# In the latent-attention stage GpSimd, not VectorE, subtracts the low parts of the projection weights

## Chip, cores and metric

One Trainium2 chip, 8 cores, one program on each. The metric is the device time of the slowest core in microseconds (us). Names: PE is TensorE (PEld its weight load), DVE is VectorE, ACT is ScalarE, POOL is GpSimd, SP issues DMAs; SPq is its queue.

## What is computed

One layer on x (2048 tokens, 1024 features): one input projection feeds three branches, latent attention (8 heads, causal softmax), stick-breaking attention (8 heads) and cross-attention into 256 memory tokens (4 heads). Cut to what matters here:

```python
proj = x @ w_in
(c_q, c_kv, k_rope, gate_a, q_b, k_b, v_b, gate_b, q_m, gate_m) = jnp.split(proj, IN_OFFSETS, axis=-1)
q_a = (_rms_norm(c_q, q_a_gain) @ w_q_b).reshape(b, s, MLA_HEADS, MLA_NOPE + MLA_ROPE)
kv_a = (_rms_norm(c_kv, kv_a_gain) @ w_kv_b).reshape(b, s, MLA_HEADS, MLA_NOPE + MLA_V)
...
s = jnp.where(k_pos <= q_pos, scores * scale, jnp.finfo(jnp.float32).min)
w = jax.nn.softmax(s, axis=-1)
o_a = jnp.einsum('bhqk,bkhd->bqhd', w, v_a)          # per block of 128 queries
y_a = (o_a.reshape(b, s, MLA_WIDTH) * jax.nn.silu(gate_a)) @ w_branch_mla
```

The three gates, the stick-breaking queries `q_b` and the memory queries `q_m` are plain columns of `x @ w_in`. They are the projection work spoken of below.

## The kernel before

Each core owns every eighth query (256 of 2048) and computes keys and values of all tokens itself. float32 operands are split into a high part (a copy to fp32r) and a low part (raw minus high), so a product is three matmuls: high*high, high*low, low*high. The stages follow each other with a barrier between them: keys and values of all tokens; latents and queries; latent attention (`attend`, soft=True); stick-breaking attention (`attend`, soft=False); branch products, merge and output.

**The fill.** Inside `attend` PE also works on a `Projection`: 20 jobs in this stage (12 gate blocks, 4 of `q_b`, 4 of `q_m`), each 24 matmuls of 128x256 cut into 4 parts. `schedule` (L725) spreads the parts over the steps by fixed weights; two jobs (`PRE`) run ahead of the first step. Job j uses weight unit j. Units lie in a ring (`Units`, L633) of two raw tiles and two high/low pairs. When job j has ended, in the order of each engine: ACT reads the result out of PSUM (`read_job`, L1035) and makes the high part of unit j+2 (`high`, L670); DVE makes its low part (`low`, L676: a TENSOR_TENSOR of 128x1024, raw minus high, both in SBUF), which PE waits for before job j+2 and SP before it loads unit j+4 into the raw tile (`load`, L664). Units 0 and 1 are split by DVE in the stage before.

**The passes.** `attend` runs passes h = 0 to 8 of 10 steps (0 to 9). Pass h computes the scores of head h (steps 0, 3, 6) and the second half of head h-1: PE turns its weights 128x128 at a time (`turn`, L936, steps 0 to 7), ACT makes the high part of the turned block (L1019), DVE its low part from PSUM (L1121), PE multiplies by v two steps later (`times_v`, L953). The turn of a step also waits for the low part of two steps before. On DVE, in program order, a step is: L1121; the fill's low part if a job ended (L676); at steps 1, 4, 7 the scores from PSUM to SBUF with their maximum (L1094), at step 4 also a 128x1 maximum of two (L1098) and after each of the last two the negated maximum (L1103), which ACT's exponential (L1011) waits for; at steps 3 to 6 a quarter of the next head's keys (`split_k`, L1081: 128x512, raw minus high, both in SBUF); L1133 at step 8 copies the turned inverses out of PSUM, L1140 at step 9 adds output halves. Jobs end in pass:step 0:4, 0:8, 1:2, 1:8, 2:4, 3:0, 3:6, 4:2, 4:8, 5:4, 6:0, 6:6, 7:2, 7:8, 8:3, 8:5, 8:7 and after 8 (jobs 2, 3, and so on up to 19).

POOL in this stage splits v for each head, once per pass (`split_v`: a conversion L1191 and a TENSOR_TENSOR of 128x1024 L1193, for every second head after a DMA of v), and scales the output at the end of the pass (L1213). SP issues, in program order, the fill's loads by `fill_ends`, and the keys of head h+2 at step 6 (`load_k`, L861), which waits until the last quarter of the key split has been done. So a wait of SP for a low part also holds every later load.

Of the kernel before, what the change touches and what calls it, by code (L numbers as in the profile page):

```python
# [35 lines left out]
QL, KVL, ROPE, NOPE, VD, H = 256, 128, 32, 64, 64, 8  # L36
# [21 lines left out]
def as_f32(ap):  # L58
    return ap.bitcast(F32)
# [685 lines left out]
PRE = 2  # L745
# [5 lines left out]
STEPS = PAIRS + LAG  # L751
# [15 lines left out]
def attend(nc, soft, kT, kpT, v, q_hi, q_lo, q_raw, mask_in, ident, k_raw, v_raw, v_here, after_k, after_v, spare,  # L767
# [20 lines left out]
    with Scope(nc) as c:  # L788
# [22 lines left out]
        fill = project(c, n)  # L811
# [7 lines left out]
        v_high, v_low = c.sem(n + "v_high"), c.sem(n + "v_low")  # L819
# [7 lines left out]
        gated = c.sem(n + "gated")  # L827
# [4 lines left out]
        def k_cols(i):  # L832

            q = i if soft else (i + 2) % KQ
            return slice(q * CH, (q + 1) * CH)

        fill_parts, fill_ends = fill.schedule((H + 1) * STEPS + 1)

        def own_rows(h):

            return slice(0, HD) if h % 2 == 0 else slice(HD, P)

        def w_cols(s):
            t, key = SEG[s]
            return slice(t * WIDE + key, t * WIDE + key + WIDE)

        def turn_part(t, i):

            return t if ORDER[i] < PAIRS // 2 else t[:, :, P:]

        def steps():
            for h in range(H + 1):
                for step in range(STEPS):
                    yield h, step, h * STEPS + step
# [220 lines left out]
        @block.vector  # L1075
        def _(dve):
            def split_k(h, i):
                u, cols = h % KBUF, k_cols(i)
                dve.wait_ge(k_high, KQ * h + i + 1)
                if soft:  # L1080
                    dve.tensor_tensor(k_lo[u][:, cols], k_raw[:, cols], as_f32(k_hi[u][:, cols]), ALU.subtract  # L1081
                                      ).then_inc(k_low, 1)
                else:
                    dve.tensor_tensor(k_hi[u][HD:, cols], k_raw[HD:, cols], as_f32(k_hi[u][HD:, cols]), ALU.subtract
                                      ).then_inc(k_low, 1)

            def to_sbuf(h, s):

                sc, u = 3 * h + s, h % 2
                if h >= 2 and s == 0:  # L1090
                    dve.wait_ge(turned, ITEMS * (h - 1))
                    dve.wait_ge(exp_done, 2 * (h - 1))
                dve.wait_ge(scored, sc + 1)
                dve.tensor_scalar(w[u][:, w_cols(s)], sps[sc % 2][:], 1.0, None, ALU.mult, ALU.max,  # L1094
                                  accum_out=stat[:, u, TOP + s:TOP + s + 1]).then_inc(freed, 1)
                dve.wait_ge(freed, sc + 1)
                if s == 1:
                    dve.tensor_tensor(stat[:, u, TOP_B:TOP_B + 1], stat[:, u, TOP:TOP + 1],  # L1098
                                      stat[:, u, TOP + 1:TOP + 2], ALU.max).then_inc(top_done, 1)
                    dve.wait_ge(top_done, h + 1)  # L1100
                if s:
                    t, top = SEG[s][0], TOP_B if s == 1 else TOP + s
                    dve.tensor_scalar(stat[:, u, NEG + t:NEG + t + 1], stat[:, u, top:top + 1], -scale, None, ALU.mult  # L1103
                                      ).then_inc(neg_done, 1)

            def scan(h, s):

                sc = 3 * h + s
                t, key = SEG[s]
                at = t * (WIDE + 1) + key  # L1110
                dve.wait_ge(freed, sc + 1)
                if s == 1:
                    dve.wait_ge(scanned, sc)
                row = keep[:, at:at + WIDE][:, ::-1]
                dve.tensor_tensor_scan(row, row, row, keep[:, at + WIDE:at + WIDE + 1], ALU.mult, ALU.bypass  # L1115
                                       ).then_inc(scanned, 1)

            def low(h, i):
                at, bank = PAIRS * h + i, tps[(ITEMS * h + i) % 2]
                dve.wait_ge(turn_high, at + 1)  # L1120
                dve.tensor_tensor(turn_part(wT_lo[:, at % WT], i), turn_part(bank[:], i),  # L1121
                                  as_f32(turn_part(wT_hi[:, at % WT], i)), ALU.subtract).then_inc(turn_low, 1)

            def invert(h):
                dve.wait_ge(exp_done, 2 * (h + 1))
                dve.reciprocal(stat[:, h % 2, INV:INV + 2], stat[:, h % 2, SUM:SUM + 2]).then_inc(inverted, 1)

            def copy_inverse(h):
                rows, at = own_rows(h), ITEMS * h + PAIRS
                dve.wait_ge(turned, at + 1)  # L1130
                if h:
                    dve.wait_ge(gated, h)
                dve.tensor_copy(inv_rows[rows], tps[at % 2][rows, 0]).then_inc(turn_low, 1)  # L1133

            def add_halves(h):
                rows = own_rows(h)
                dve.wait_ge(other_done, h + 1)
                if h:
                    dve.wait_ge(gated, h)
                dve.tensor_tensor(o_sum[rows], ops[rows, 0:NQ], o_other[rows], ALU.add).then_inc(summed, 1)  # L1140

            for i in range(KQ):
                split_k(0, i)
            fill.low(dve, fill.w.RING)
            if not soft:
                dve.wait_ge(q_high, 1)
                dve.tensor_tensor(q_lo[:], q_raw, as_f32(q_hi[:]), ALU.subtract).then_inc(q_low, 1)
                for t in range(QT):
                    one = (t + 1) * WIDE + t + t * WIDE
                    dve.memset(keep[:, one:one + 1], 1.0).then_inc(ones_set, 1)  # L1150
                dve.wait_ge(ones_set, QT)
            for j in range(1, PRE):
                fill.low(dve, j + fill.w.RING)
            for h, step, g in steps():
                if h and step < PAIRS:
                    low(h - 1, step)
                for j in fill_ends[g]:
                    fill.low(dve, j + fill.w.RING)
                if h < H:
                    if soft and step in (1, 4, 7):  # L1160
                        to_sbuf(h, step // 3)
                    if not soft and step in (2, 5, 8):
                        scan(h, step // 3)
                    if not soft and (h, step) == (0, 9):
                        dve.wait_ge(sig_done, 1)
                        dve.tensor_tensor(gates, gates, sig, ALU.mult).then_inc(gates_done, 1)
                    if K_STEP <= step < K_STEP + KQ and h + 1 < H:
                        split_k(h + 1, step - K_STEP)
                if h and soft:
                    if step == 3:  # L1170
                        invert(h - 1)
                    if step == PAIRS:
                        copy_inverse(h - 1)
                if h and step == STEPS - 1:
                    add_halves(h - 1)
            for j in fill_ends[-1]:
                fill.low(dve, j + fill.w.RING)

        @block.gpsimd
        def _(pool):  # L1180
# [22 lines left out]
            def output(h):  # L1203

                rows, blk = own_rows(h), (0 if soft else 4) + h // 2
                pool.wait_ge(summed, h + 1)
                if soft:
                    pool.wait_ge(turn_low, ITEMS * (h + 1))
                    by = inv_rows[rows]
                else:  # L1210
                    pool.wait_ge(gates_done, 1)
                    by = gates[rows, blk]
                pool.tensor_tensor(og[rows, blk], o_sum[rows], by, ALU.mult).then_inc(gated, 1)  # L1213

            for h in range(H + 1):
                if h >= 2:
                    pool.wait_ge(gated, h - 1)
                if h < H:
                    split_v(h)
                    if not soft:  # L1220
                        for s in range(3):
                            weigh(h, s)
                if h == 0 and not soft:
                    pool.wait_ge(gates_done, 1)
                    pool.tensor_tensor(og[:, 0:4], og[:, 0:4], gates[:, 0:4], ALU.mult).then_inc(sig_done, 1)
                if h:
                    pool.wait_ge(v_low, min(h + 1, H))
                    if not soft:
                        pool.wait_ge(weighted, 3 * min(h + 1, H))
                        pool.wait_ge(sig_done, 2)  # L1230
                    output(h - 1)


def finish(nc, w_last, ring, q_mem, og, gates_mem, merge_gates, m_raw, m_hi, m_lo, late, x_own, ln, ident, out):
# [572 lines left out]
```

## Time and profile before

| | us |
|---|---|
| median of 3 runs | 834.51 (830.49 to 835.77) |
| profiled execution, span of the slowest core (6) | 842.6 |
| spans of the cores in it | 824.9 to 842.6 |
| dies, median span and granted clock | 828.6 at 0.905 (cores 0 to 3), 838.3 at 0.881 (cores 4 to 7) |
| busy in the span: PE, DVE, ACT, POOL | 715.3 (85%), 462.9 (55%), 363.7 (43%), 177.8 (21%) |

The profiled execution's own time is known only by its span. A row of a timeline reads: start, duration, engine, line, operation, output<-inputs, partitions x elements; in brackets the idle time before it and what ended that. A row of windows reads: length, busy time of PE, PEld, DVE, ACT, POOL with their counts, granted PE clock (1.00 is full), share of the DMA engines, GB/s.

### The profile page before, as it was taken

What the parts mean: (1) busy time and instruction counts of PE and PEld (TensorE: products, weight loads), DVE (VectorE), ACT (ScalarE), POOL (GpSimd) and SP (SyncE); (2) the same over time, 40 slices, a digit from 0 to 9 for tenths busy, and PEclk for the clock granted to TensorE, in tenths of its full rate; (3) what the DMA queues carried; (4) which work ended last, traced back from release to release, by engine and by line L of the source; (5) the groups of instructions that cost most, each with busy time, mean ns of one, the idle gap of its engine ahead of it and who ended that gap; (6) DMA issues with size and microseconds to landing.
All of it is one profiled execution on the core that took longest, in us unless ns stands there. A gap on an engine that the chain in (4) does not pass through costs nothing. (4 is left out here: it accounts for less than half of the span.)

```text
span 842.6 us, 11048 instructions; the slowest of 8 cores (824.9 to 842.6 us)
## 1 busy us (share of the span) xinstructions
PE 715.3 (85%) x4316; PEld 658.4 (78%) x4316; DVE 462.9 (55%) x684; ACT 363.7 (43%) x608; POOL 177.8 (21%) x116
## 2 busy tenths in 40 slices
PE   4999999999969666988988967698977788798894
PEld 3899998998948565978887966687867778798873
DVE  3431120220155524776866556978888965548644
ACT  3331220210134425645656656465655645635332
POOL 0000000000010020040311022855373741002380
PEclk9888988899988777989999988787889889888888
DMA  7742136311106774545363434353542414374341
GB/s 191 218 125 75 53 110 209 88 63 51 39 13 209 272 204 116 150 124 128 99 149 102 125 101 121 103 128 98 138 112 59 121 47 138 138 257 143 100 126 50
DMA packets 47379, 103.09 MB, mean 122 GB/s; under 512 B 3040, under 2 KB 19808, under 8 KB 44768
## 3 DMA queue, kind: packets, MB, share of 16 engines
q1 hardware_dynamic: 47328, 102.39, 41.8%
q8 instruction: 34, 0.56, 0.3%
q14 instruction: 17, 0.14, 0.1%
HBM read 84.03 MB, written 18.35 MB: 121 GB/s over the span
## 5 line engine op out<-in xcount | busy, mean ns | idle before, releaser
L676 DVE TENSOR_TENSOR ring_w_lo<-ring_w_raw,ring_w_hi 128x1024 fp32r<-128x1024 f32 x54 | 78.0, 1445 | 28.8 <-ACT ring_w_hi L670 28.7
L235 PE MATMUL tok_ps<-wt_hi,x_hi 128*128 128x336 f32 x256 | 85.4, 334 | 0.3 <-DVE wt_lo L299 0.3
L237 PE MATMUL tok_ps<-wt_hi,x_lo 128*128 128x336 f32 x256 | 85.4, 334 | 0.0
L236 PE MATMUL tok_ps<-wt_lo,x_hi 128*128 128x336 f32 x256 | 85.3, 333 | 0.0
L1200 POOL TENSOR_TENSOR sb_w<-sb_w,sb_keep 128x1024 f32<-128x1024 f32 x24 | 64.9, 2706 | 92.7 <-DVE sb_keep L1115 92.7
L709 PE MATMUL sb_job_ps<-xo_hi,ring_w_hi 128*128 128x256 f32 x192 | 63.6, 331 | 13.9 <-ACT merge_gates L1037 8.0
L709 PE MATMUL mla_job_ps<-xo_hi,ring_w_hi 128*128 128x256 f32 x160 | 51.0, 318 | 17.6 <-ACT arena_b L1035 9.2
L1115 DVE TENSOR_TENSOR_SCAN sb_keep<-sb_keep 128x1024 f32<-128x1024 f32 x24 | 64.4, 2683 | 1.4 <-ACT sb_w L1005 1.3
L216 PE MATMUL k_ps<-x_hi,wk_hi 128*128 128x512 f32 x128 | 53.1, 415 | 12.3 <-DVE wk_lo L299 12.3
L670 ACT ACTIVATE ring_w_hi<-ring_w_raw 128x1024 fp32r<-128x1024 f32 x54 | 57.0, 1057 | 8.4 <-PE mem_score L1439 4.1
L711 PE MATMUL sb_job_ps<-xo_hi,ring_w_lo 128*128 128x256 f32 x192 | 59.2, 308 | 0.0
L710 PE MATMUL sb_job_ps<-xo_lo,ring_w_hi 128*128 128x256 f32 x192 | 59.2, 308 | 0.0
L324 DVE COPY v_stage<-tok_ps 128x176 f32<-128x176 f32 x16 | 5.5, 342 | 92.0 <-ACT lat_sq L282 92.0
L1019 ACT ACTIVATE sb_wT_hi<-sb_turn 128x256 fp32r<-128x256 f32 (+1 forms) x64 | 31.6, 500 | 56.1 <-PE sb_turn L936 55.9
L936 PE MATMUL sb_turn<-ident,sb_w 128*128 128x128 f32 x192 | 35.4, 298 | 23.1 <-DVE sb_wT_lo L1121 23.1
L709 PEld LDWEIGHTS sb_job_ps<-xo_hi,ring_w_hi 128*128 128x128 f32 x192 | 42.3, 220 | 15.9 <-issue 15.4
L235 PEld LDWEIGHTS tok_ps<-wt_hi,x_hi 128*128 128x128 f32 x256 | 53.2, 208 | 0.8 <-DVE wt_lo L299 0.6
L236 PEld LDWEIGHTS tok_ps<-wt_lo,x_hi 128*128 128x128 f32 x256 | 53.1, 208 | 0.2
L237 PEld LDWEIGHTS tok_ps<-wt_hi,x_lo 128*128 128x128 f32 x256 | 53.1, 207 | 0.0
L217 PE MATMUL k_ps<-x_lo,wk_hi 128*128 128x512 f32 x128 | 52.7, 412 | 0.0
L218 PE MATMUL k_ps<-x_hi,wk_lo 128*128 128x512 f32 x128 | 52.7, 412 | 0.0
L423 POOL MEMSET q_eps<- 128x1 f32 x1 | 0.1, 99 | 236.5 <-POOLq L75 236.5
(294 smaller groups left out, 2118.5 us busy)
## 6 DMA issues: line engine op xcount, KB each, us to landing
ring_w_raw<-in_w_gate SPq DMA_DIRECT2D x24, 512.0 KB, 3.8
ring_w_raw<-in_w_own SPq DMA_DIRECT2D x20, 512.0 KB, 4.9
ring_w_raw<-in_w_last SPq DMA_DIRECT2D x19, 512.0 KB, 4.1
x_raw<-in_xT SPq DMA_DIRECT2D x16, 512.0 KB, 5.1
k_raw<-kbT SPq DMA_DIRECT2D x16, 512.0 KB, 6.7
fin_w_raw<-in_w_last SPq DMA_DIRECT2D x9, 512.0 KB, 4.0
kbT<-kv_w_raw SPq DMA_DIRECT2D x4, 1024.0 KB, 4.1
vb<-v_stage SPq DMA_DIRECT2D x16, 256.0 KB, 2.2
```

The source lines that it names most:

```text
L216: pe.matmul(kps[b][:], wk_hi[:, k, cols], x_hi[:, u, k], start=(k == 0), stop=False)
L217: pe.matmul(kps[b][:], wk_hi[:, k, cols], x_lo[:, u, k], start=False, stop=False)
L235: pe.matmul(out, x_hi[:, u, k, rows], wt_hi[:, k, cols], start=(k == 0), stop=False)
L236: pe.matmul(out, x_hi[:, u, k, rows], wt_lo[:, k, cols], start=False, stop=False)
L237: mm = pe.matmul(out, x_lo[:, u, k, rows], wt_hi[:, k, cols], start=False, stop=(k == KT - 1))
L670: act.activation(self.parts(u)[0], self.raw[u % self.RAW], ACT.Copy).then_inc(self.high_done, 1)
L676: dve.tensor_tensor(lo, self.raw[u % self.RAW], as_f32(hi), ALU.subtract).then_inc(self.low_done, 1)
L709: pe.matmul(self.bank[:, 0:NQ], wh, xh, start=(k == 0), stop=False)
L710: pe.matmul(self.bank[:, 0:NQ], wh, xl, start=False, stop=False)
L711: mm = pe.matmul(self.bank[:, 0:NQ], wl, xh, start=False, stop=(k == KT - 1))
L1115: dve.tensor_tensor_scan(row, row, row, keep[:, at + WIDE:at + WIDE + 1], ALU.mult, ALU.bypass).then_inc(scanned, 1)
L1200: pool.tensor_tensor(w[u][:, w_cols(s)], w[u][:, w_cols(s)], keep[:, at + 1:at + WIDE + 1], ALU.mult).then_inc(weighted, 1)
```

## The change

In the soft stage (latent attention) DVE no longer issues `fill.low`; POOL does, in `low_of_job`, in POOL's own program order: two jobs ahead of everything, then, in each pass, after the split of v and before the scaling of the output, the jobs that end in that pass. After each subtraction POOL waits for its completion. The last job's stands behind all passes. The hard (stick-breaking) stage keeps its order.

```diff
             for i in range(KQ):
                 split_k(0, i)
-            fill.low(dve, fill.w.RING)
             if not soft:
+                fill.low(dve, fill.w.RING)
                 dve.wait_ge(q_high, 1)
...
-            for j in range(1, PRE):
-                fill.low(dve, j + fill.w.RING)
+                for j in range(1, PRE):
+                    fill.low(dve, j + fill.w.RING)
             for h, step, g in steps():
                 if h and step < PAIRS:
                     low(h - 1, step)
-                for j in fill_ends[g]:
-                    fill.low(dve, j + fill.w.RING)
+                if not soft:
+                    for j in fill_ends[g]:
+                        fill.low(dve, j + fill.w.RING)
...
-            for j in fill_ends[-1]:
-                fill.low(dve, j + fill.w.RING)
+            if not soft:
+                for j in fill_ends[-1]:
+                    fill.low(dve, j + fill.w.RING)
...
+            def low_of_job(j):
+                u = fill.first + j + fill.w.RING
+                fill.low(pool, j + fill.w.RING)
+                if u < fill.w.units:
+                    fill.w.wait_split(pool, u)
+
+            if soft:
+                for j in range(PRE):
+                    low_of_job(j)
             for h in range(H + 1):
                 if h >= 2:
                     pool.wait_ge(gated, h - 1)
...
+                if soft:
+                    if h < H:
+                        pool.wait_ge(v_low, h + 1)
+                    for step in range(STEPS):
+                        for j in fill_ends[h * STEPS + step]:
+                            low_of_job(j)
                 if h:
                     pool.wait_ge(v_low, min(h + 1, H))
...
                     output(h - 1)
+            if soft:
+                pool.wait_ge(gated, H)
+                for j in fill_ends[-1]:
+                    low_of_job(j)
```

## Rows read from the trace of the kernel before

**Rows 1.** Cores of the profiled execution: span, granted clock.
```profile
core 6: 842.6 us, clock 0.878
```

**Rows 2.** Windows, core 6: latent-attention stage, all engines; then L676 alone (DVE).
```profile
298.70:490.80 192.10, 164.09 (x1136) 151.84 (x1137) 121.60 (x212) 108.50 (x192) 35.02 (x25) 0.93 0.50 133
...
298.00:490.00 192.00, 25.28 (x20) 0.93 0.50 132
```

**Rows 3.** Waits of PE, core 6, same stage: us, times, longest.
```profile
PE mla_turn L964 <- DVE mla_wT_lo L1121: 4.4, 4, 1.8
...
PE mla_turn L936 <- DVE mla_wT_lo L1121: 4.3, 3, 2.0
...
PE mla_o L953 <- DVE mla_wT_lo L1121: 2.5, 4, 1.0
```

**Rows 4.** Timeline of POOL, core 6: start, us, what.
```profile
360.71 2.37 POOL L1193 TENSOR_TENSOR mla_v_two<-arena_c,mla_v_two 128x1024 fp32r<-128x1024 f32 x1
...
403.27 2.73 POOL L1193 TENSOR_TENSOR mla_v_two<-arena_c,mla_v_two 128x1024 fp32r<-128x1024 f32 x1
...
439.15 2.38 POOL L1193 TENSOR_TENSOR mla_v_two<-arena_c,mla_v_two 128x1024 fp32r<-128x1024 f32 x1
```

**Rows 5.** Timeline of DVE, core 6, the subtractions of two SBUF operands.
```profile
360.91 2.20 DVE L1098 TENSOR_TENSOR mla_stat<-mla_stat 128x1 f32<-128x1 f32 x1
...
386.26 1.22 DVE L676 TENSOR_TENSOR ring_w_lo<-ring_w_raw,ring_w_hi 128x1024 fp32r<-128x1024 f32 x1 [0.26 <-ACT ring_w_hi L670]
...
387.40 0.68 DVE L1081 TENSOR_TENSOR mla_k_lo<-k_raw,mla_k_hi 128x512 fp32r<-128x512 f32 x1
...
405.03 1.52 DVE L1081 TENSOR_TENSOR mla_k_lo<-k_raw,mla_k_hi 128x512 fp32r<-128x512 f32 x1 [0.69 <-ACT mla_k_hi L989]
...
407.07 0.68 DVE L1081 TENSOR_TENSOR mla_k_lo<-k_raw,mla_k_hi 128x512 fp32r<-128x512 f32 x1
...
441.65 0.68 DVE L1081 TENSOR_TENSOR mla_k_lo<-k_raw,mla_k_hi 128x512 fp32r<-128x512 f32 x1
...
447.42 1.23 DVE L676 TENSOR_TENSOR ring_w_lo<-ring_w_raw,ring_w_hi 128x1024 fp32r<-128x1024 f32 x1 [0.25 <-ACT ring_w_hi L670]
```

**Rows 6.** Timeline of PE, core 6: the waits on those chains.
```profile
364.54 0.80 PE L936 MATMUL mla_turn<-ident,mla_w 128*128 128x128 f32 x4 [1.99 <-DVE mla_wT_lo L1121]
...
388.74 0.34 PE L953 MATMUL mla_o<-mla_wT_hi,mla_v_two 128*128 128x160 f32 x1 [1.03 <-DVE mla_wT_lo L1121]
...
408.41 0.34 PE L953 MATMUL mla_o<-mla_wT_hi,mla_v_two 128*128 128x160 f32 x1 [0.29 <-DVE mla_wT_lo L1121]
...
434.96 0.44 PE L936 MATMUL mla_turn<-ident,mla_w 128*128 128x128 f32 x2 [0.48 <-DVE mla_wT_lo L1121]
...
445.96 0.35 PE L709 MATMUL mla_job_ps<-xo_hi,ring_w_hi 128*128 128x256 f32 x1 [1.29 <-ACT arena_a L1035]
...
449.90 0.34 PE L953 MATMUL mla_o<-mla_wT_hi,mla_v_two 128*128 128x160 f32 x1 [1.02 <-DVE mla_wT_lo L1121]
...
469.95 0.44 PE L936 MATMUL mla_turn<-ident,mla_w 128*128 128x128 f32 x2 [0.69 <-DVE arena_c L1133]
```

**Rows 7.** Start of the stage, core 6: DVE, then the DMA queue.
```profile
309.62 1.23 DVE L676 TENSOR_TENSOR ring_w_lo<-ring_w_raw,ring_w_hi 128x1024 fp32r<-128x1024 f32 x1 [1.14 <-ACT ring_w_hi L670]
...
308.51 2.69 SPq L664 DMA_DIRECT2D ring_w_raw<-in_w_own  x2
...
311.25 0.45 SPq L861 DMA_DIRECT2D k_raw<-kpT  x1
...
322.86 0.55 PE L709 MATMUL mla_job_ps<-xo_hi,ring_w_hi 128*128 128x256 f32 x1 [8.03 <-ACT arena_b L1035]
```

**Rows 8.** End of the stage, core 6: DVE, then the DMA queue.
```profile
488.14 1.23 DVE L676 TENSOR_TENSOR ring_w_lo<-ring_w_raw,ring_w_hi 128x1024 fp32r<-128x1024 f32 x1 [1.28 <-ACT ring_w_hi L670]
...
489.39 0.33 SPq L664 DMA_DIRECT2D ring_w_raw<-in_w_gate  x1
```

**Rows 9.** Windows, core 6, after the wait at 362: PE busy first, PEclk.
```profile
369.00:371.00 2.00, 2.00 (x11) 2.00 (x11) 1.19 (x4) 1.17 (x2) 0.00 (x0) 0.50 1.07 270
```

## The prediction

> **What bounds the kernel now.** The cores come first: the slowest spans 842.6 us [rows 1], 8.1 over the median of 834.51. I work out a difference on its trace and add that to the median. The change touches one stage, so the next view is the windows of it: 192.1 us from one barrier to the next, in which PE is busy 164.1, DVE 121.6, ACT 108.5 and POOL 35.0 [rows 2]. PE bounds the stage and DVE is second. Then the waits of PE: it stood 4.4, 4.3 and 2.5 us, 11.2 in all, for low parts that DVE makes of the turned weights [rows 3]. Those three are all that a less loaded DVE could give back to PE. The timelines then show in which passes they stand and what DVE did just before.
>
> **What leaves DVE.** 20 subtractions of L676, 25.3 us busy, 1.26 each [rows 2], usually 1.22 or 1.23 [rows 5]. A gain appears only where PE waits for something that stood behind one.
>
> **What comes to POOL.** The trace has no ring subtraction on POOL. The nearest row is its subtraction of v, of the same size and types, 2.37 and 2.38 us undisturbed [rows 4]; I take 2.35. A lower bound is DVE's 1.23, an upper one the 2.73 of the row that was disturbed. 20 x 2.35 = 47 us over 35.0 makes 82 of 192: POOL doesn't become full. So three things decide: how much later each low part is, what it is queued behind, and what it does to DVE.
>
> **What it does to DVE.** At 360.91 DVE began a maximum of 128x1, two SBUF operands, and took 2.20 us; POOL's subtraction ran from 360.71 to 363.08, and DVE's ended at 363.11. At 405.03 a quarter of the keys took 1.52 us in place of 0.68 and ended at 406.55, behind POOL's that ran from 403.27 to 406.00 [rows 4, 5]. So a DVE subtraction of two SBUF operands waits until POOL's has ended, then does its own work of 0.55; L1081 and L1098 are of this kind, and by the code 32 and 8 of them lie in this stage (four quarters and one maximum for each of 8 heads). The turned weights' low part and the score copy read PSUM and one SBUF operand at most, and I count no wait for them.
>
> The Trainium skill (SBUF — State Buffer, Who interferes with whom) says that a DVE instruction with two SBUF inputs contends with a GpSimd one that reads SBUF, and that the first holds the shared port for its whole instruction. By that rule, the trace agrees: 2.20 us for 128x1. With the rule the sum is the +5.0 below, without it (engines independent) the -3.3 of the first rival; it speaks against this change.
>
> **The sum, along the stage.** Each term is the move of what PE waits for.
>
> Start. The low part of job 1 ran at 309.62 to 310.85, after it SP issued a ring load and then the keys of head 1 at 311.25; PE resumed only at 322.86, after 8.03 us, because ACT's order has those keys ahead of the job's result [rows 7]. On POOL the low part ends at 311.97: 1.1 later, and the keys with it. +1.1.
>
> Passes 0 and 1. Jobs 2 to 5: the first of PE's longer waits for DVE is the one that ends at 364.54 [rows 6], in pass 2, and POOL is free of anything but the split of v. 0, and up to 0.5 either way.
>
> Pass 2. Job 6 stands ahead of the score copy, the maximum at 360.91 and the low part that PE awaited 1.99 us until 364.54 [rows 5, 6]. Without it DVE comes 1.15 earlier, but POOL's split of v is in the way as before: between 0 and -1.15; -0.6.
>
> Pass 3. Job 8's low part ran on DVE at 386.26, the last quarter of the keys right behind at 387.40, then the low part that ended PE's wait at 388.74 [rows 5, 6]. POOL would start at the same 386.26, since ACT's high part releases it, and end at 388.61. The quarter is ready by then and waits for it: 388.61 in place of 387.40. +1.2. DVE loses here although its own work is gone.
>
> Pass 4. Job 9 ends in step 2, but POOL first splits v, which waits for its DMA and ends at 406.00. The quarter already waiting gets in until 406.55; then POOL subtracts until 408.90. The last quarter, at 407.07 before, waits for that, and behind it stands PE's wait until 408.41 [rows 4 to 6]. +1.8. Job 10's follows with nothing of DVE beside it. Job 11 needs job 9's unit at about 411 in shifted time, so the late low part itself is covered by some 2 us; SP's load behind it precedes the keys' load, which has to wait for the last quarter anyway.
>
> Pass 5. The split of job 11 meets the maximum L1098 as DVE's own did: 1.15 gained, 1.2 lost. 0.
>
> Pass 6. Job 12's low part leaves DVE ahead of PE's 0.48 wait at 434.96: -0.5. It comes to POOL behind the split of v, which ends at 441.53, so it runs to 443.9, and the keys' quarter of 441.65 waits 2.2. PE has the next turn at 443.65 and would start it 1.5 late, but stood 1.29 for ACT until 445.96 afterwards: 0.4 of it is left. Then job 13's, at 447.42, repeats pass 3 ahead of the wait until 449.90 [rows 4 to 6]: +1.2. Together +1.1.
>
> Pass 7. Job 15's subtraction stands ahead of the copy that PE awaited 0.69 at 469.95 [rows 6]: -0.7.
>
> End. The last low part ran at 488.14, and SP's load behind it at 489.39 is what the barrier follows [rows 8]. POOL's ends at 490.49. +1.1.
>
> Sum: 1.1 - 0.6 + 1.2 + 1.8 + 1.1 - 0.7 + 1.1 = +5.0.
>
> **Clock.** After the wait until 364.54 PE's granted clock was 0.50, the lower of its two levels, 1.2 GHz, with PE busy all 2.00 us of the window 369 to 371 [rows 9]. Such a stretch, some 6 us long, with PE busy about 4.8, costs up to 2.4 us of PE's work. The waits of passes 3, 4 and 6 grow from 1.03, 0.29 and 1.02 to some 2.1 to 2.2, as long as that of pass 2, which gets shorter. Bounds: -2.4 (pass 2's stretch goes) to +7.2 (three come). I take half of one, +1.2.
>
> **Forecast.** +5.0 + 1.2 = +6.2 us, 0.74%: 834.51 + 6.2 = 840.7. About 1% either way, 8.3 us, is what a measurement of this kernel can tell from no change. So the likeliest result is "within 1%, on the slow side".
>
> **Rivals.**
> First, DVE is simply relieved, its waits for POOL costing nothing. Then pass 2 gives 1.15, pass 3 1.03, pass 5 1.15, pass 6 0.48 + 1.02 and pass 7 0.69, 5.5 together, less 1.1 at each end: -3.3, 831.2. For it: DVE is busy 121.6 of 192.1 and PE waits for it. Against it: the two stretched rows. Beyond it, if all 11.2 us of waits went: -9.0, 825.5. The Trainium skill (Perfetto Trace Analysis, Optimizing Scalar/DVE Operations) says that moving work to GpSimd may make sense when DVE is saturated and, in the same place, that their shared port may spoil it; here DVE isn't saturated.
>
> Second, the clock decides: each of the three lengthened waits (388, 408, 449) brings a stretch at 0.50, since each is then as long as the one that ended at 364.54. Then +5.0 + 3 x 2.4 = +12.2, 846.7, slower by 1.5%. For it: [rows 9]. Against it: this stretch is the only one I price, and part of it was hidden behind DVE's chain.
>
> Third, POOL's program order: in passes 4 and 6 the low parts of jobs 9 and 12 wait for the DMA of v, some 13 and 9 us longer than now. They are covered by some 2 us; if v lands 4 us later than in this trace, 2 us are paid twice: +6.2 + 4 = +10.2, 844.7. For it: in SP's queue a ring load then also holds the keys. Against it: both margins are the same pattern on every pass.
>
> Fourth, that the change does nothing measurable because the terms cancel: 834.5; this is inside the forecast's class.
>
> **Chances.** Forecast 0.58 (its own range 837 to 844), first rival 0.14 (with 0.04 for its far end), clock 0.18, order 0.05, nothing 0.05. Over 842.9 lie the clock, the order and a small part of the forecast: 0.26. Under 826.2: 0.05. The rest, 0.69, is within 1%. The range goes from 830.5, which takes in the first rival, to 847.5, past the second.
>
> **What would show it.** In the changed profile: no L676 on DVE in the stage and 20 on POOL at about 2.35 us; quarters of the keys (L1081) of 1.5 to 2.5 us beside them; PE's waits before L953 at the end of passes 3, 4 and 6 about 2.1 us; PE's restart after its 8 us wait 1.1 later; the stage some 5 to 6 us longer than 192.1. Wrong would be: L1081 at 0.68 beside a POOL subtraction, a stage shorter than 192, or PE waiting on a job's first matmul for POOL (the third rival).

## The result and the profile after

837.81 us median against 830.75 (5 runs each): ratio 1.0079, 95% interval 1.0059 to 1.0098. The change makes the kernel 0.8% slower, 6.6 us by that ratio; 0.74% and 6.2 us were forecast. The forecast time, 840.7 us, was built on a median of 834.51 from three runs; with five the kernel before came to 830.75, and so the measured 837.81 lies lower too. The profiled execution spans 834.2 us on its slowest core, 7. In the profiles of the kernel before and of e7, cores 4 to 7 ran at a lower granted clock, so spans aren't compared; I compare the stage, from barrier to barrier, and give the mean of cores 0 to 3 beside that of all eight.

The stage and its work on core 3; windows of the kernel before, then of the changed one (length, busy us of PE, PEld, DVE, ACT, POOL, clock, DMA share, GB/s):

```profile
286.20:473.50 187.30, 161.31 (x1136) 149.18 (x1137) 120.74 (x212) 108.32 (x191) 36.32 (x24) 0.96 0.53 136
```
```profile
281.10:475.60 194.50, 164.30 (x1136) 152.09 (x1137) 112.23 (x192) 108.73 (x192) 81.65 (x45) 0.93 0.50 131
```

DVE is 8.5 us less busy, POOL 45 us more, and the stage 7.2 us longer. DVE is rid of some 25 us of subtractions, but others grew: in the mean of the eight cores the 32 key quarters (L1081) took 24.2 us in all before and 35.9 after, the eight maxima (L1098) 3.3 and 7.3. Over all cores the stage went from 190.3 to 195.9 us (cores 0 to 3: 189.2 to 195.9). On the slowest core all 20 subtractions of L676 are on POOL, and PE's waits for DVE grew from 11.2 [rows 3] to 15.1 us. First the windows of L676 alone on core 7 in the changed kernel (length, DVE, POOL, clock, DMA share, GB/s), then PE's waits there (us in all, number of waits, longest):

```profile
283.00:482.00 199.00, 0.00 (x0) 49.06 (x20) 0.95 0.51 128
```
```profile
PE mla_o L953 <- DVE mla_wT_lo L1121: 5.5, 4, 2.2
...
PE mla_turn L936 <- DVE mla_wT_lo L1121: 5.2, 6, 2.3
...
PE mla_turn L964 <- DVE mla_wT_lo L1121: 4.4, 3, 1.8
```

The timelines of POOL, DVE and PE show why, on core 7, in passes 3, 4 and 6 (compare [rows 4 to 6]):

```profile
370.95 2.38 POOL L676 TENSOR_TENSOR ring_w_lo<-ring_w_raw,ring_w_hi 128x1024 fp32r<-128x1024 f32 x1 [5.21 <-ACT ring_w_hi L670]
...
391.52 5.47 POOL L676 TENSOR_TENSOR ring_w_lo<-ring_w_raw,ring_w_hi 128x1024 fp32r<-128x1024 f32 x2
...
427.86 2.40 POOL L1195 TENSOR_TENSOR mla_v_two<-arena_c,mla_v_two 128x1024 fp32r<-128x1024 f32 x1
...
430.33 2.37 POOL L676 TENSOR_TENSOR ring_w_lo<-ring_w_raw,ring_w_hi 128x1024 fp32r<-128x1024 f32 x1
```
```profile
371.36 2.52 DVE L1081 TENSOR_TENSOR mla_k_lo<-k_raw,mla_k_hi 128x512 fp32r<-128x512 f32 x1 [0.78 <-ACT mla_k_hi L989]
...
392.51 2.25 DVE L1081 TENSOR_TENSOR mla_k_lo<-k_raw,mla_k_hi 128x512 fp32r<-128x512 f32 x1
...
428.47 1.79 DVE L1098 TENSOR_TENSOR mla_stat<-mla_stat 128x1 f32<-128x1 f32 x1
...
430.37 2.87 DVE L1081 TENSOR_TENSOR mla_k_lo<-k_raw,mla_k_hi 128x512 fp32r<-128x512 f32 x1
...
436.66 2.50 DVE L1081 TENSOR_TENSOR mla_k_lo<-k_raw,mla_k_hi 128x512 fp32r<-128x512 f32 x1 [0.77 <-ACT mla_k_hi L989]
```
```profile
374.53 0.34 PE L953 MATMUL mla_o<-mla_wT_hi,mla_v_two 128*128 128x160 f32 x1 [2.24 <-DVE mla_wT_lo L1121]
...
395.41 0.34 PE L953 MATMUL mla_o<-mla_wT_hi,mla_v_two 128*128 128x160 f32 x1 [1.86 <-DVE mla_wT_lo L1121]
...
433.90 0.65 PE L936 MATMUL mla_turn<-ident,mla_w 128*128 128x128 f32 x4 [2.26 <-DVE mla_wT_lo L1121]
...
439.82 0.34 PE L953 MATMUL mla_o<-mla_wT_hi,mla_v_two 128*128 128x160 f32 x1 [1.16 <-DVE mla_wT_lo L1121]
```

A key quarter of 128x512 that takes 0.68 us alone took 2.52, 2.25, 2.87 and 2.50 us, and the maximum L1098, 0.16 us alone, took 1.79. Read the first: POOL's subtraction runs from 370.95 to 373.33; DVE's began at 371.36 and ended at 373.88, 0.55 behind. The seven other cores say the same: in the changed kernel 52 key quarters of the eight cores began while GpSimd ran a subtraction of the weights, and each ended 0.55 us behind it, after 0.94 to 2.91 us; the 181 with no GpSimd instruction beside them took 0.67 to 0.69.

PE's wait that ended pass 3 was 1.03 us on every core before and is 2.23 on every core now. The one that ended pass 4 was 0.29 on every core; it is 1.86 on four cores (0, 1, 5 and 7) and still 0.29 on the others. The one that ended pass 6 went from 0.9 to 1.7 in the mean.

Lengths of the passes, us, mean of 8 cores. A pass is taken to end where PE starts on the block of the wait at 388.74 in [rows 6] (the first 128x160 matmul of L953); the first column runs from the barrier to the end of pass 1, the last from the end of pass 8 to the next barrier.

| | 0, 1 | 2 | 3 | 4 | 5 | 6 | 7 | 8 | end | stage |
|---|---|---|---|---|---|---|---|---|---|---|
| before | 48.4 | 21.3 | 19.7 | 18.7 | 19.2 | 22.0 | 16.2 | 19.3 | 5.4 | 190.3 |
| after | 48.9 | 21.0 | 19.8 | 20.5 | 20.3 | 23.2 | 16.5 | 19.1 | 6.6 | 195.9 |
| difference | +0.5 | -0.3 | +0.1 | +1.8 | +1.1 | +1.2 | +0.3 | -0.3 | +1.2 | +5.6 |
| of it PE's idle time | +1.0 | -0.5 | +0.9 | +1.1 | +0.2 | +1.2 | 0.0 | -0.2 | +1.2 | +4.8 |
| of it PE's busy time | -0.5 | +0.2 | -0.9 | +0.7 | +0.9 | 0.0 | +0.3 | 0.0 | 0.0 | +0.8 |
| forecast without clock | +1.1 | -0.6 | +1.2 | +1.8 | 0 | +1.1 | -0.7 (7 and 8) | | +1.1 | +5.0 |

PE's idle time in the stage, the window's length less its busy time, rose from 27.3 to 32.1 us in the same mean, +4.8 of the +5.6. The forecast without clock is one of waits, so the row of idle time is the one to hold it against.

Pass 3's wait did grow, yet its length didn't, and pass 5 grew without a longer wait (but for core 7, where PE was idle 3.15 us in place of 1.78). The clock is what lies between. Core 3, pass 5, before, then after:

```profile
391.94:411.03 19.09, 17.31 (x125) 15.89 (x126) 15.17 (x27) 10.83 (x19) 4.17 (x3) 1.00 0.42 111
```
```profile
390.62:411.05 20.43, 18.65 (x124) 17.15 (x125) 13.24 (x25) 10.72 (x19) 8.26 (x5) 0.92 0.44 115
```

In pass 5 PE was idle 1.78 us both times (19.09 - 17.31, 20.43 - 18.65), but its granted clock was 1.00 before and 0.92 after. On cores 0 to 3 that clock was 0.98 to 1.00 in pass 5 before and 0.92 after; in pass 3 it was 0.91 to 0.98 before and 0.96 to 1.00 after. Pass 4's +1.8 is part wait, part clock as well: on three of these four cores it ran at 0.92 after, at 1.00 before.

### The profile page after: what moved, and what is told of

It is laid out like the page before. It is cut to its first block and busy times, and to the rows that moved or that the text cites. A ratio compares the mean times of both kernels' runs of the same rounds, so it can differ in the third digit from the quotient of the medians.

```text
span 834.2 us, 11077 instructions; the slowest of 8 cores (824.9 to 834.2 us)
## 1 busy us (share of the span) xinstructions
PE 693.3 (83%) x4316; PEld 636.1 (76%) x4316; DVE 452.0 (54%) x664; ACT 363.4 (44%) x608; POOL 223.9 (27%) x136
## 5 line engine op out<-in xcount | busy, mean ns | idle before, releaser
L235 PE MATMUL tok_ps<-wt_hi,x_hi 128*128 128x336 f32 x256 | 81.6, 319 | 1.8 <-DVE wt_lo L299 1.8
L237 PE MATMUL tok_ps<-wt_hi,x_lo 128*128 128x336 f32 x256 | 81.9, 320 | 0.0
L236 PE MATMUL tok_ps<-wt_lo,x_hi 128*128 128x336 f32 x256 | 81.4, 318 | 0.0
L676 POOL TENSOR_TENSOR ring_w_lo<-ring_w_raw,ring_w_hi 128x1024 fp32r<-128x1024 f32 x20 | 49.1, 2453 | 114.8 <-ACT ring_w_hi L670 114.1
L709 PE MATMUL sb_job_ps<-xo_hi,ring_w_hi 128*128 128x256 f32 x192 | 63.3, 330 | 16.2 <-ACT merge_gates L1037 9.1
L709 PE MATMUL mla_job_ps<-xo_hi,ring_w_hi 128*128 128x256 f32 x160 | 50.0, 312 | 19.4 <-ACT arena_b L1035 11.7
L216 PE MATMUL k_ps<-x_hi,wk_hi 128*128 128x512 f32 x128 | 51.2, 400 | 12.8 <-DVE wk_lo L299 12.8
L676 DVE TENSOR_TENSOR ring_w_lo<-ring_w_raw,ring_w_hi 128x1024 fp32r<-128x1024 f32 x34 | 52.3, 1542 | 14.8 <-ACT ring_w_hi L670 14.7
L1081 DVE TENSOR_TENSOR mla_k_lo<-k_raw,mla_k_hi 128x512 fp32r<-128x512 f32 x32 | 35.9, 1133 | 36.1 <-ACT mla_k_hi L989 36.0
L217 PE MATMUL k_ps<-x_lo,wk_hi 128*128 128x512 f32 x128 | 50.8, 397 | 0.0
L218 PE MATMUL k_ps<-x_hi,wk_lo 128*128 128x512 f32 x128 | 50.8, 397 | 0.0
L235 PEld LDWEIGHTS tok_ps<-wt_hi,x_hi 128*128 128x128 f32 x256 | 48.8, 190 | 2.3 <-DVE wt_lo L299 2.1
```

Of the source, the lines that this page charges most:

```text
L216: pe.matmul(kps[b][:], wk_hi[:, k, cols], x_hi[:, u, k], start=(k == 0), stop=False)
L217: pe.matmul(kps[b][:], wk_hi[:, k, cols], x_lo[:, u, k], start=False, stop=False)
L235: pe.matmul(out, x_hi[:, u, k, rows], wt_hi[:, k, cols], start=(k == 0), stop=False)
L236: pe.matmul(out, x_hi[:, u, k, rows], wt_lo[:, k, cols], start=False, stop=False)
L237: mm = pe.matmul(out, x_lo[:, u, k, rows], wt_hi[:, k, cols], start=False, stop=(k == KT - 1))
L676: dve.tensor_tensor(lo, self.raw[u % self.RAW], as_f32(hi), ALU.subtract).then_inc(self.low_done, 1)
```

## The experiments

Stages are in us, all eight cores (in brackets cores 0 to 3); before is 190.3 (189.2), after 195.9 (195.9). Ratios are to the kernel before, with 95% intervals. A stage comes from one profiled execution of each kernel, a ratio from five or more runs of each. Over the thirteen kernels the change of the time by the ratio lies on average 1.2 us above the change of the stage, so 190.3 is probably some 1 us too long for the kernel before, and a difference of stages under 2 us shows little by itself.

One number follows the cause through the runs: PE's wait ahead of L953 at the end of pass 3, which is nearly the same on all eight cores of a run. It is 1.03 us before and 2.23 in the changed kernel, 2.22 with only two jobs on GpSimd (e4), 1.15 with its subtractions in halves (e9), 0.41 with memsets in their place (e2), and 0.26 (e5) and 0.43 (e6) with the key quarter out of the way.

**e1_ends_dve.** VectorE keeps the low parts of jobs 0, 1 and 19. In this and every other mixed kernel each of DVE's subtractions also waits for the one before it, wherever made.

```diff
+ON_DVE = (0, 1, 19)
...
-            if not soft:
+            if not soft or 0 in ON_DVE:
                 fill.low(dve, fill.w.RING)
...
             def low_of_job(j):
+                if j in ON_DVE:
+                    return
```

> The changed kernel, but VectorE keeps the low parts of jobs 0, 1 and 19, so both ends of the stage are as before. Forecast's theory: the start gives back 1.1 us and the end 1.2, the stage falls from 195.9 (mean of the 8 cores in the changed kernel) to 193.6, the time is about 2.3 us under that of the changed kernel, ratio to before 1.005. If the loss is only GpSimd holding VectorE's key subtractions inside the passes, the ends give nothing: stage 195.9. If it is the clock, no fixed amount comes back and the stage stays within 1 us of 195.9.

Stage 194.1 (193.2), ratio 1.0068 (1.0041 to 1.0096). The end is back at 5.4 us, the first column at 47.6 from 48.9: 2.5 us from both ends. Passes 4 and 7 were 1.0 and 0.8 longer than in the changed kernel, so the stage gained 1.8, and the ratio can't tell it from that of the changed kernel. PE's idle time was no longer in those two passes (2.6 after 3.1 us, 0.0 in both); it is their clock that was lower. The ends are terms of their own, about 1.2 each.

**e2_write_only.** GpSimd's subtractions of the weights become memsets.

```diff
-                fill.low(pool, j + fill.w.RING)
+                    lo = fill.w.parts(u)[1]
+                    pool.wait_ge(fill.w.high_done, u - fill.w.first + 1)
+                    for i in range(2):
+                        pool.memset(as_f32(lo), 0.0).then_inc(zeroed, 1)
+                        pool.wait_ge(zeroed, 2 * j + i + 1)
+                    pool.memset(as_f32(lo[:, 0:256]), 0.0).then_inc(fill.w.low_done, 1)
```

> The changed kernel with GpSimd's 20 subtractions replaced by memsets of the low parts (1024, 1024 and 256 columns, waited for one by one, some 2.3 to 2.7 us together), at the same places and behind the same waits; the low parts of the fill's weights are left at zero. They write SBUF but read nothing. If what costs is that VectorE's subtractions of two SBUF operands wait for a GpSimd instruction that reads SBUF: key subtractions take 0.68 beside the memsets, passes 3, 4 and 6 lose the excess of 1.2 to 1.8 us each and PE's waits there shrink, the stage is 190 to 191 us, near that of before. If what costs is the lateness alone (GpSimd's length and order, the load behind it): the stage stays at 195 to 196, and the key subtractions still aren't stretched. If any GpSimd instruction blocks: stretched as in the changed kernel, 196.

Stage 188.0 (188.5), ratio 0.9989 (0.9964 to 1.0014): 7.9 us less than the changed kernel, with POOL's work nearly as long (2.3 us for a job) and at the same places. Pass 3 on core 7, POOL, DVE, PE:

```profile
368.22 1.96 POOL L1224 MEMSET ring_w_lo<- 128x1024 f32 x2 [6.12 <-ACT ring_w_hi L670]
...
370.24 0.31 POOL L1226 MEMSET ring_w_lo<- 128x256 f32 x1
```
```profile
368.65 0.69 DVE L1082 TENSOR_TENSOR mla_k_lo<-k_raw,mla_k_hi 128x512 fp32r<-128x512 f32 x1 [0.77 <-ACT mla_k_hi L990]
```
```profile
370.00 0.34 PE L954 MATMUL mla_o<-mla_wT_hi,mla_v_two 128*128 128x160 f32 x1 [0.41 <-DVE mla_wT_lo L1122]
...
383.52 0.66 PE L937 MATMUL mla_turn<-ident,mla_w 128*128 128x128 f32 x4 [3.18 <-DVE mla_wT_lo L1122]
```

The last key quarter runs in 0.69 us in the middle of the memsets, and PE waits 0.41 where it waited 2.24. On the eight cores 66 key quarters began beside a memset, and they took 0.67 to 0.69 us. So inside the passes it isn't GpSimd's time, place or queue that costs, but that its instruction reads SBUF while DVE's reads two operands. At the end of the stage it is its time: the last column is 6.6 us here too. The low parts are left at zero, and what that does to PE's own work no run separates; so the waits and the 0.69 us are the evidence, more than the stage.

Passes 2 and 3 came out 2.2 and 1.9 shorter than before: that is the relief which the change was robbed of, with some clock in it (PE's idle time fell 1.6 and 0.9). But pass 4 stayed at 20.5, 1.9 over before, half of it idle time: PE's 3.18 us until 383.52 stands there, and behind it DVE's key quarter, which waited 5.68 us for ACT and ACT for the keys' DMA. On this core the keys were issued at the end of pass 3 and landed some 10 us later, so part of a gain in pass 3 is given back there.

**e3_early_jobs.** On GpSimd the low parts of jobs that end in steps 0 to 2 go ahead of the split of v.

```diff
+                if soft:
+                    for step in range(STEPS):
+                        if step <= 2:
+                            for j in fill_ends[h * STEPS + step]:
+                                low_of_job(j)
                 if h < H:
                     split_v(h)
```

> The changed kernel, but on GpSimd the low parts of jobs that end in steps 0 to 2 of a pass (jobs 4, 7, 9, 12, 14) stand before the split of v, not behind it. Theory that the order on GpSimd, through the weight load that SP issues behind it together with the keys, makes pass 5 1.2 us longer (keys landed 10.4 us after their issue, 6.8 before): pass 5 returns to 18.8, pass 4's last key quarter and pass 6's second are no longer held (-1.8 and -0.4), stage 192.5 to 193. Rival, that pass 5 is longer for another reason than the order: only passes 4 and 6 gain, stage 194. If order doesn't matter at all: 195.9.

Stage 196.4 (196.4), ratio 1.0085 (1.0051 to 1.0119). Passes 4, 5 and 6 fell to 19.1, 19.4 and 22.7, as forecast for pass 4, but the first column rose to 50.2 and pass 7 to 19.2, so nothing was won. On cores 0 to 3 PE's idle time in pass 5 was 1.8 us in all three kernels, so it wasn't a load that lengthened pass 5: it is its clock, which is at 0.92 on all four in the changed kernel and on one of the four here. What rose has the cause of the change itself, in new places. The split of v now comes later on GpSimd and meets the maximum L1098, two SBUF operands as well: a second one in passes 0 and 1 took some 1.3 us on seven cores, and the one in pass 7 2.0 to 2.25 us on all eight, where it was 0.16 in the changed kernel. The negated maximum, ACT's exponential and the next turned block come later with it: PE waited 0.8 us more for DVE in the first column and 1.0 us in pass 7, in which it hadn't waited at all; the rest of pass 7's growth is in PE's busy time.

**e4_two_on_pool.** The kernel before with only jobs 8 and 13 on GpSimd (ON_DVE has all others).

> VectorE keeps all low parts but those of jobs 8 and 13, which GpSimd makes; each subtraction also waits for the one before it. Theory of the hold: each of the two meets the last key quarter, passes 3 and 6 are 1.2 us longer than before (22.0 and 23.6), the others as before, stage 190.3 + 2.4 = 192.7. Theory of relief: VectorE is rid of two subtractions right ahead of a low part that PE waits for, passes 3 and 6 get about 1 us shorter, stage 188.3. Theory that lateness in GpSimd's order is the cost: GpSimd is free at both places, no change, 190.3.

Stage 193.2 (193.1), ratio 1.0026 (1.0003 to 1.0048). Passes 3 and 6 are 1.0 and 0.8 longer. Pass 7, in which nothing differs from before, is 1.3 longer with no idle time of PE in either: its granted clock was 0.83 to 0.91 on six of the eight cores, 1.00 on the others (before 0.98 to 1.00). POOL and DVE on core 2, in pass 3:

```profile
365.11 2.37 POOL L678 TENSOR_TENSOR ring_w_lo<-ring_w_raw,ring_w_hi 128x1024 fp32r<-128x1024 f32 x1 [8.66 <-ACT ring_w_hi L670]
```
```profile
365.53 2.50 DVE L1084 TENSOR_TENSOR mla_k_lo<-k_raw,mla_k_hi 128x512 fp32r<-128x512 f32 x1 [0.78 <-ACT mla_k_hi L992]
```

Two subtractions of 20, put where a key quarter follows, cost a third of the whole loss by the ratio (0.26% of 0.79%, with an interval that nearly reaches 1): with DVE's own 1.22 us gone each of them still loses PE about 1 us, and PE's wait at the end of pass 3 is that of the changed kernel on every core. The stage alone would make it half, but 1.3 of its 2.9 us is pass 7's clock.

**e5_late_quarter, e6_late_quarter_before.** The last key quarter one step later on DVE, in the changed kernel and in the kernel before.

```diff
-                    if K_STEP <= step < K_STEP + KQ and h + 1 < H:
+                    last = K_STEP + KQ - 1
+                    if K_STEP <= step < last + (not soft) and h + 1 < H:
                         split_k(h + 1, step - K_STEP)
+                    if soft and step == last + 1 and h + 1 < H:
+                        split_k(h + 1, KQ - 1)
```

> The changed kernel, but VectorE splits the last key quarter in step 7, behind the low part of the last turned block and the copy of the third score segment, not in step 6. If what the change costs is that this quarter waits for GpSimd with the low part PE needs behind it, the waits of passes 3, 4 and 6 go: 1.2 + 1.8 + 1.2 us back and up to 1 us more of the wait that the kernel before has there, less what the later load of the next keys gives back (SP issues it behind the quarter, some 1.3 us later, and in passes 4 and 5 ScalarE stands for keys). Stage 190.5 to 192.5 from 195.9. If the quarter isn't the carrier, the stage stays at 195 to 196; if the keys' load decides, it gets longer than 196.

> The kernel before with the same later place of the last key quarter, all low parts on VectorE. The low part that PE awaits at the end of a pass comes 0.6 us earlier in each pass with such a wait, 2 to 3 us over the stage, less the later key loads: stage 188 to 189.5 from 190.3 if the quarter's 0.6 us is on PE's path, 190.3 if not, above 191 if the keys' load decides.

Stages 194.3 (194.6) and 191.4 (190.9), ratios 1.0078 (1.0054 to 1.0103) and 1.0032 (1.0009 to 1.0056). e5 missed its forecast of 190.5 to 192.5; e6 came out above 191, as was expected if the keys' load decides. With the quarter out of the way passes 3 and 6 gain, 0.9 and 1.9 over the changed kernel, 1.1 and 0.9 over the kernel before: in e5 PE's waits at the ends of passes 3, 4 and 6 fell from 2.2, 1.1 and 1.7 us to 0.3, 0 and 0. But pass 4 is at 21.1, pass 5 at 20.9, and in e6 pass 2 went from 21.3 to 23.0. The load of the next keys waits for this quarter, and ACT then waited longer for the keys' DMA: in pass 2 0.75 us before, 3.3 in e6, 4.1 in e5; in pass 5 0.5, 2.6 and 4.0. In pass 6 of e5 PE also waited for a low part on GpSimd, on all eight cores, 0.5 to 3.2 us. So the quarter carries the waits at the ends of the passes, and its place is a bargain between two waits. By the ratios the later place loses in the kernel before and changes nothing in the changed one.

**e7_clear_jobs, e8_clear_late.** Only jobs 3, 4, 5, 7, 10 and 14 to 18 on GpSimd, `ON_DVE = (0, 1, 2, 6, 8, 9, 11, 12, 13, 19)`; e8 with the later quarter too.

> GpSimd makes only the low parts of jobs 3, 4, 5, 7, 10, 14 to 18, none of which meets a key quarter that PE's path hangs on; VectorE keeps the others, with both ends of the stage. Theory of the hold: nothing is lost, passes 2 to 6 as before within 0.5 us, the relief is worth 0.2 to 0.7 in all, stage 189.6 to 190.3, ratio 1.000. If GpSimd's subtractions cost wherever they stand: half of the loss inside the passes, stage 192 to 193.

> The two together: jobs as in the kernel where GpSimd makes only the low parts of jobs 3, 4, 5, 7, 10 and 14 to 18, and the last key quarter in step 7. If both effects add, the stage is 188 to 189, under that of the kernel before (190.3) by 1 to 2 us, ratio 0.998; if the later key loads eat it, 190 to 191.

e7: stage 188.4 (188.6), ratio 1.0004 (0.9981 to 1.0028). Ten subtractions moved to GpSimd cost nothing where no key quarter follows on PE's path, and gain nothing that the time shows. e8: 194.5 (195.4), ratio 1.0068 (1.0042 to 1.0095): the two don't add, the first column and pass 2 grew by 1.5 and 2.7.

**e9_halves, e10_halves_ends, e11_v_halves_before.** GpSimd's subtractions cut into two of half the width: those of the fill in e9; those and v's, with the ends on DVE, in e10; v's alone in the kernel before, e11.

```diff
-                fill.low(pool, j + fill.w.RING)
+                    for i in range(2):
+                        c = slice(i * CH, (i + 1) * CH)
+                        a = pool.tensor_tensor(lo[:, c], raw[:, c], as_f32(hi[:, c]), ALU.subtract)
+                    a.then_inc(fill.w.low_done, 1)
```

> The changed kernel with each of GpSimd's 20 subtractions cut into two of 512 columns. If VectorE waits for the one GpSimd instruction that runs, it gets in between the halves: a key quarter is held 1.1 us less, so pass 3 (19.8), 4 (20.5) and 6 (23.2) lose 1.1, 1.1 and 1.5 of their length, the longest key subtractions fall from 2.9 us to about 1.9, the stage from 195.9 to 192.5. If it waits for all of GpSimd's work in its queue, or if lateness decides, the stage stays at 195 to 196.5.

> Halves as there, also of GpSimd's subtraction of v, and VectorE keeps the low parts of jobs 0, 1 and 19. The ends give 1.2 us each, v's halves up to 1 us in pass 2, 4 and 6: stage 189 to 190.5, ratio to before 0.998 to 1.001. If halves don't matter: 194, as with the ends alone, ratio 1.005 to 1.007.

> The kernel before with only GpSimd's subtraction of v in this stage cut into two. The 128x1 maximum that took 2.20 us and the key quarter of 1.52 us are held up to 1.2 us less; pass 2 and pass 6 get 0.3 to 1 us shorter, the stage 189 to 190 from 190.3. If the hold reaches over the halves: 190.3.

e9: stage 191.7 (191.8), ratio 1.0039 (1.0012 to 1.0066), 4.2 us of the stage's loss back and, by the ratio, half of the time's. Passes 2, 3 and 6 gained 1.7, 1.2 and 1.4, pass 4 only 0.3. Pass 3 on core 3, POOL's two halves and DVE's quarter:

```profile
373.12 2.97 POOL L1225 TENSOR_TENSOR ring_w_lo<-ring_w_raw,ring_w_hi 128x512 fp32r<-128x512 f32 x2 [5.54 <-ACT ring_w_hi L670]
```
```profile
373.53 1.43 DVE L1081 TENSOR_TENSOR mla_k_lo<-k_raw,mla_k_hi 128x512 fp32r<-128x512 f32 x1 [0.77 <-ACT mla_k_hi L989]
```

The quarter now takes 1.43 us and ends at 374.96, 1.13 before the two halves do (376.09); the halves take 2.97 together, 0.6 more than a whole one undisturbed (2.38): the second seems to be held in turn. On all eight cores this quarter took 1.43 or 1.44 us, where it was 2.51 or 2.52. e10: 188.9 (190.1), ratio 0.9996 (0.9980 to 1.0011), no longer slower than before. e11: 188.2 (188.3), ratio 0.9974 (0.9954 to 0.9994): the one kernel of thirteen whose interval lies under 1, by so little (0.26%) that a gain isn't shown.

**e12_clear_halves.** The jobs of e7 in halves, v in halves.

> GpSimd makes the low parts of jobs 3, 4, 5, 7, 10 and 14 to 18 only, each in two halves, and splits v in halves too; VectorE keeps the rest. The clear jobs alone gave a stage of 188.4 us and a ratio of 1.0004, v's halves alone 188.2 and 0.9974, the kernel before 190.3. If the two add: stage 186.5 to 188, ratio 0.995 to 0.998. If v's halves are all there is to gain: 188.2, ratio 0.997 to 0.999. If both were the spread between executions: 190, ratio 1.000.

Stage 188.3 (187.6), ratio 0.9986 (0.9969 to 1.0004). No gain beyond e11's is to be seen.

## Why the prediction was right, and where a step missed

- **What comes to POOL.** 2.35 us was taken, 2.34 to 2.41 were measured undisturbed, 2.453 in the mean of 20 with the disturbed ones.
- **What it does to DVE** was the step that everything hung on, and it held. L1081 beside GpSimd's subtractions took 2.25 to 2.87 us in the rows above. The Trainium skill (SBUF — State Buffer, Who interferes with whom) says that only a GpSimd instruction that reads SBUF contends with such a DVE instruction, not one that only writes it: by that rule, the trace agrees, 0.69 us beside memsets in e2. The first rival (relief, its waits costing nothing) fell with it; e2 is what it would have looked like, -7.9 us against the changed kernel and -2.3 against the kernel before, with the late end still in it.
- **Start and end.** +1.1 and +1.1 forecast; moving them back returned 1.3 and 1.2 (e1). PE's longest wait in the first column, the restart that was forecast 1.1 later, went from 7.9 to 9.0 us in the mean of eight cores.
- **Pass 3.** The wait was forecast to grow by 1.2; it grew from 1.03 to 2.23 on every core.
- **Pass 4.** Its length came out at the forecast +1.8, but by luck: only four of the eight cores had the longer wait, PE's idle time grew by 1.1 us, and the other 0.7 is busy time of PE at a lower clock. This term was too large.
- **Pass 6.** The wait ahead of the turn grew from 0.5 to 1.9 us in the mean, as forecast (1.5 late), and the wait for ACT behind it hid 0.8 of that, not 1.1. The one at the end grew by 0.8, not 1.2. The sum, +1.2, is that of the forecast (+1.1).
- **Pass 2.** -0.6 forecast, -0.5 of idle time measured, but not only for the reason given: job 6's subtraction, behind the split of v, also held a key quarter there, 2.7 to 2.9 us on seven cores, which the prediction doesn't count.
- **Pass 7.** -0.7 forecast, -0.2 of idle time measured over passes 7 and 8: PE's wait of 0.69 fell only to 0.45. This term was mis-sized.
- **Clock.** +1.2 forecast as half of one stretch, the middle of wide bounds; PE's busy time in the stage rose 0.8 us (5.6 of length less 4.8 of idle time), 1.8 on cores 0 to 3 alone. The stretches moved, from pass 3 to passes 4 and 5, more than they grew. Where they fall wasn't forecast, which is why pass 3 shows +0.1 for a wait grown by 1.2 and pass 5 +1.1 for hardly any. The second rival (three stretches, +12.2) didn't come.
- **Order on POOL.** On core 7 the low part of job 9 did come 13 us late, as forecast, and PE waited for no weight in the changed kernel. The third rival stayed away, though e5, with other shifts, had one such wait on every core, 0.5 to 3.2 us.

So the mechanism was right and shown; that 0.74% met 0.79% so closely is in part luck, since the terms of passes 4 and 7 missed by 0.7 and 0.5 us to opposite sides and the clock's was a guess between bounds.

What stays open: how much of the growth of passes 0 to 2 in e6 and e8 is the later keys. In pass 2 (1.7 and 2.7 us longer) ACT waited 2.6 and 3.3 us longer for their DMA, but PE's idle time grew by only 0.5 and 1.5, and the rest is busy time at a lower clock. No run moved the keys' load alone. Nor was it shown what decides in which pass the low clock falls.

## What to carry to other kernels

Before moving an elementwise operation from VectorE to GpSimd, look for what follows on VectorE while GpSimd's runs: a VectorE instruction with two SBUF operands waits for the whole of it, so a freed 1.22 us can cost 2.2 of waiting (0.68 became 2.87). Where the move is wanted, keep to places where only PSUM-fed or one-operand work follows, or cut GpSimd's instruction into shorter ones so that VectorE gets in between. And ask what the last operation of a stage is on: at a barrier the slower engine's extra time is paid in full.

## What the runs showed of the hardware

- A GpSimd memset doesn't hold a VectorE subtraction of two SBUF operands (0.69 us beside it), a GpSimd subtraction does (2.25 to 2.87 us in the rows above), and in the kernel before a conversion did too (on core 6 L1081 took 1.48 us beside one of v).
- What reads PSUM isn't held: in the changed kernel 20 score copies (L1094) began during a GpSimd subtraction of weights and took 1.21 to 1.23 us, and 43 low parts of turned weights (L1121, 128x512) 0.68 to 0.69, as without one. Nor is L1103, which has one SBUF operand (0.15 us).
- Between two GpSimd instructions queued back to back, a waiting VectorE subtraction gets in first: cutting one GpSimd instruction in two brought the key quarter from 2.52 to 1.43 us.
- The granted clock of PE moved its low stretches from one pass to another with waits that grew by 1 to 2 us. With the same 1.78 us of idle time pass 5 took 19.0 to 19.1 us at 1.00 and 20.4 at 0.92; with none at all pass 7 took 16.2 us at 1.00 and 18.9 at 0.83 (e4).
